# Block attention's head pairs inside the levels of the delta rule's inverse

## The edit

The order of the input projection's chunks is altered so that queries and keys of heads 0 to 3 come first, and two chunks (`in2(2)`) stand ahead of the levels. Scores, turns and outputs of the head pairs are put between and behind a level's two products; maxima (DVE) and exponentials (ACT) are put between the level steps of these engines. To free banks, both second products of a level go to the two halves of bank 2, and the outputs of four heads, both token tiles, share one bank (bank 0 for heads 0 to 3, bank 1 for heads 4 to 7), each half scaled when it is done. The root of the gated norm comes after the last pair.

```diff
-IN2_ORDER = [6, 7, 8, 9, 10, 11, 12, 4, 0, 1, 2, 3, 5, 13]
+IN2_ORDER = [6, 7, 8, 9, 10, 11, 12, 4, 0, 2, 1, 3, 5, 13]
+IN2_BANKS = (0, 7, 0, 7, 0, 7, 3, 4, 0, 7, 0, 7, 7, 7)
...
# ScalarE, tile 1
-            for h in range(0, MH, 2):
-                moba_exp(h)
-                moba_exp(h + 1)
-                if h == 2:
-                    act.wait_ge(y_ms, 5)
-                    nc.scalar.activation(ms2, ms2, ACT.Sqrt, bias=epsc, scale=1.0 / GD).then_inc(y_root, 1)
-                moba_turned(h)
-                moba_turned(h + 1)
+            level_out(1, 1)
+            level_out(1, 2)
+            moba_exp(0)
+            moba_exp(1)
+            level_out(1, 3)
+            in2_evac()
+            moba_turned(0)
+            moba_turned(1)
+            level_out(1, 4)
+            moba_exp(2)
+            moba_exp(3)
+            level_out(1, 5)
+            in2_evac()
+            moba_turned(2)
+            moba_turned(3)
+            level_out(1, 6)
+            moba_exp(4)
+            moba_exp(5)
+            in2_evac()
+            gu_out(1)
+            moba_turned(4)
+            moba_turned(5)
+            moba_exp(6)
+            moba_exp(7)
+            moba_turned(6)
+            moba_turned(7)
+            in2_evac()
+            act.wait_ge(y_ms, 5)
+            nc.scalar.activation(ms2, ms2, ACT.Sqrt, bias=epsc, scale=1.0 / GD).then_inc(y_root, 1)
...
# VectorE, tile 1
+            def moba_scaled(half):
+                hs = slice(4 * half, 4 * half + 4)
+                dve.wait_ge(moba_e, MH // 2 * (half + 1))
+                link(v.reciprocal(rz[:, :, hs], rz[:, :, hs]))
+                dve.wait_ge(moba_y, MH // 2 * (half + 1))
+                for t in range(NT):
+                    ins = v.tensor_tensor(Y2[:, t, 256 * half:256 * (half + 1)].rearrange("p (h e) -> p h e", h=4),
+                                          bank[half][:, 256 * t:256 * (t + 1)].rearrange("p (h e) -> p h e", h=4),
+                                          bc(rz[:, t, hs], 2, MD), ALU.mult)
+                return ins
...
+            a_out(1)
+            t_begin(1)
+            pt_out(1)
+            level_end(1, 1)
             moba_max(0)
             moba_max(1)
+            level_end(1, 2)
+            level_end(1, 3)
+            moba_max(2)
+            moba_max(3)
+            level_end(1, 4)
+            level_end(1, 5)
+            moba_max(4)
+            moba_max(5)
+            level_end(1, 6)
+            moba_max(6)
+            moba_max(7)
+            dve.wait_ge(u1_done, 2)
+            v.tensor_tensor(gU_of[1], gU_of[1], bank[2][:, :].rearrange("p (a b) -> p a b", a=4), ALU.subtract)\
+             .then_inc(pt_ready, 1)
+            moba_scaled(0)
...
             dve.wait_ge(u1_done, 3)
             link(v.tensor_copy(Y2[:, 1, 512:1024], bank[2][:, :]))
...
             v.memset(zr, 0.0).then_inc(y_ms, 1)
+            moba_scaled(1).then_inc(mix_ready, 1)
             dve.wait_ge(y_root, 5)
             link(v.reciprocal(ms2, ms2))
             gdn_scale(0)
             gdn_scale(1)
...
# TensorE
                     for r in BLOCKS:
-                        ins = mm(bank[5][r, cols], gW_of[c][r, h, :], gTTb_of[c][r, h, :], start=True, stop=True)
+                        ins = mm(bank[2][r, turned_cols], gW_of[c][r, h, :], gTTb_of[c][r, h, :], start=True, stop=True)
...
+            def moba_outputs(a):
+                pe.wait_ge(in2_out, N_GDN + (11, 13)[a // 2])
+                pe.wait_ge(moba_T_out, 2 * a + 2)
+                out = bank[a // 2]
+                for h in (2 * a, 2 * a + 1):
+                    cols = slice(h * MD, (h + 1) * MD)
+                    at = h % 4 * MD
+                    mm(out[:, at:at + MD], softT[:, h % 2, 0:P], mv[:, 0, cols], start=True, stop=True)
+                    for k in range(2):
+                        ins = mm(out[:, 256 + at:256 + at + MD], softT[:, h % 2, (1 + k) * P:(2 + k) * P], mv[:, k, cols],
+                                 start=k == 0, stop=k == 1)
+                    ins.then_inc(moba_y, 1)
...
+            in2(2)
+            query_keys(1)
             for s in range(1, LEVELS):
                 level_first(1, s)
+                if s == 1:
+                    moba_scores(0)
+                elif s in (3, 5):
+                    moba_turns((s - 3) // 2)
+                elif s in (4, 6):
+                    moba_outputs((s - 4) // 2)
                 level_second(1, s)
+                if s in (3, 5):
+                    moba_scores((s - 1) // 2)
                 in2(1)
+            moba_scores(3)
             solved(1)
-            query_keys(1)
+            moba_turns(2)
             in2(1)
             pe.wait_ge(uv_out, 3)
             for h in range(GH):
-                ins = mm(bank[3][:, h * P:(h + 1) * P], gwT[:, h, :], gS[:, h, :], start=True, stop=True)
+                ins = mm(bank[2][:, h * P:(h + 1) * P], gwT[:, h, :], gS[:, h, :], start=True, stop=True)
             ins.then_inc(u1_done, 1)
+            moba_outputs(2)
+            moba_turns(3)
             in2(1)
...
             pe.wait_ge(pt_ready, 3)
...
             ins.then_inc(u1_done, 1)
-            PAIRS = MH // 2
...
-            for a in range(PAIRS):
-                if a < 2:
-                    in2(1)
-                moba_turns(a)
-                if a + 1 < PAIRS:
-                    moba_scores(a + 1)
-                if a == 1:
-                    pe.wait_ge(y_ms, 5)
-                if a >= 1:
-                    moba_outputs(a - 1)
-            moba_outputs(PAIRS - 1)
+            moba_outputs(3)
```

More of the change, by code:

```diff
@@ L253, in in2_bank @@
 def in2_bank(i):
-    return 3 + AHEAD_CHUNKS.index(i) if i in AHEAD_CHUNKS else (0, 7)[i % 2]
+    return IN2_BANKS[i]
 def last_chunk_in(slot, before):
@@ L1377, in gu_out @@
                 if c == 1:
-                    nc.scalar.activation(gwT.rearrange("p a b -> p (a b)"), bank[3][:, :], ACT.Copy)
+                    nc.scalar.activation(gwT.rearrange("p a b -> p (a b)"), bank[2][:, :], ACT.Copy)
                 nc.scalar.activation(gU_of[c].rearrange("p a b -> p (a b)"), bank[1][:, :], ACT.Copy).then_inc(uv_out, 1)
@@ L1516, in _ @@
             in2_evac()
[L1517 to L1527, removed]
             def moba_exp(h):
@@ L1546, in moba_turned @@
                   .then_inc(moba_T_out, 1)
-            for h in range(0, MH, 2):
-                moba_exp(h)
-                moba_exp(h + 1)
-                if h == 2:
-                    act.wait_ge(y_ms, 5)
-                    nc.scalar.activation(ms2, ms2, ACT.Sqrt, bias=epsc, scale=1.0 / GD).then_inc(y_root, 1)
-                moba_turned(h)
-                moba_turned(h + 1)
-            in2_evac()
+            keys_by_token(1)
+            turned_a_out(1)
+            in2_evac()
+            values_by_token(1)
+            in2_evac()
[25 more added lines that the diff above has]
+            moba_turned(7)
+            in2_evac()
+            act.wait_ge(y_ms, 5)
+            nc.scalar.activation(ms2, ms2, ACT.Sqrt, bias=epsc, scale=1.0 / GD).then_inc(y_root, 1)
             for g in range(4):
@@ L2326, in level_end @@
             def level_end(c, s):
-                blocks4 = lambda b: b[:, 0:4 * HALF].rearrange("p (a b) -> p a b", a=4)
+                blocks4 = lambda n: bank[2][:, n * GH * HALF:(n + 1) * GH * HALF].rearrange("p (a b) -> p a b", a=4)
                 dve.wait_ge(t_done, (LEVELS - 1) * c + s)
@@ L2331, in level_end @@
                 if s == LEVELS - 1:
-                    v.tensor_scalar(gTT_of[c][0:HALF, :, HALF:P], blocks4(bank[5])[0:HALF], -1.0, None, ALU.mult)\
+                    v.tensor_scalar(gTT_of[c][0:HALF, :, HALF:P], blocks4(1)[0:HALF], -1.0, None, ALU.mult)\
                      .then_inc(t_in, 1)
@@ L2336, in level_end @@
                     level_mask(s + 2)
-                link(v.tensor_tensor(gT_of[c], gT_of[c], blocks4(bank[2]), ALU.subtract))
+                link(v.tensor_tensor(gT_of[c], gT_of[c], blocks4(0), ALU.subtract))
                 if s < LEVELS - 2:
-                    ins = v.tensor_tensor(gTTb_of[c], gTTb_of[c], blocks4(bank[5]), ALU.subtract)
+                    ins = v.tensor_tensor(gTTb_of[c], gTTb_of[c], blocks4(1), ALU.subtract)
                 else:
                     for r in BLOCKS:
-                        ins = v.tensor_tensor(gTT_of[c][r, :, r], gTTb_of[c][r], blocks4(bank[5])[r], ALU.subtract)
+                        ins = v.tensor_tensor(gTT_of[c][r, :, r], gTTb_of[c][r], blocks4(1)[r], ALU.subtract)
                 ins.then_inc(t_in, 1)
@@ L2495, in _ @@
             lnorm_scaled(1, 1)
[L2496 to L2503, removed]
             def moba_max(h):
@@ L2523, in gdn_scale @@
                 link(v.tensor_tensor(y, y, bc(rows[:, RW["gdn_g"]], 1, GH), ALU.mult))
+            def moba_scaled(half):
[12 more added lines that the diff above has]
+            level_end(1, 1)
             moba_max(0)
             moba_max(1)
+            level_end(1, 2)
```

(76 more changed lines are left out.)

## The program it belongs to

```python
mq, mk, mv, gqkv, gz, ga, gb = jnp.split(h @ w_in, offsets, axis=-1)
# block attention, own block only
s_own = jnp.einsum('bhqd,bhld->bhql', qc, k_own) * scale
s_own = jnp.where(kpos[None, :] <= qpos[:, None], s_own, -jnp.inf)
y_a = jnp.einsum('bhqkl,bhqkld->bhqd', softmax(s_own), v_own)
# gated delta rule, by chunks
A = jnp.where(strict, beta[..., :, None] * kk * decay, 0.0)
sol = lax.linalg.triangular_solve(eye + A, rhs, lower=True, unit_diagonal=True)
u = u_v_c - w_c @ state
o = q_dec_c @ state + qk_c @ u
o_b = rmsnorm(o_b, gdn_norm) * jax.nn.silu(gz)
x = x + jnp.concatenate([y_a, y_b], axis=-1) @ w_out
x = x + hierarchical_moe(rmsnorm(x, ffn_norm))   # 32 experts, 3 MB of weights each
```

## Where the time went without the edit

| what | value |
|---|---|
| median of 3 runs | 1300.15 us (1300.1 to 1303.42) |
| the profiled execution | 1299.99 us, span 1298.0 us, mean granted clock 0.976 |
| TensorE busy | 1145.8 us, 88% of the span |
| DVE / ACT busy | 782.8 us (60%) / 405.9 us (31%) |
| chain that ended last | PE 51%, DMA 29%, DVE 11%, ACT 4% |
| GB/s in seven slices of 32.45 us, from 974 us | 24, 195, 308, 274, 427, 425, 424 |

### Its profile

How to read it: one execution, slowest core, us unless ns; L and a number is a source line. 1 busy time by engine, 2 the same in 40 slices (tenths; PEclk the granted TensorE clock), 3 DMA queues, 4 the chain that set the end, 5 groups by cost and what they waited for, 6 DMA issues and landing times.

```text
span 1298.0 us, 16590 instructions
## 1 busy us (share of the span) xinstructions
PE 1145.8 (88%) x6014; PEld 714.7 (55%) x6014; DVE 782.8 (60%) x2091; ACT 405.9 (31%) x1134; POOL 297.4 (23%) x271
## 2 busy tenths in 40 slices
PE   6999999999988998868788998988999799867797
PEld 4887889755544554323344543444978785323342
DVE  4687877989667766677678888755631416211112
ACT  2313532345323343234223454323421513000012
POOL 0000000554434344334434444541020000000000
PEclk9999999999999999998999999999999799988999
DMA  9934465899999999999999999997470477999996
GB/s 381 380 132 163 178 239 199 342 423 420 422 421 421 421 421 421 420 422 417 423 414 405 384 422 420 421 421 323 204 301 24 195 308 274 427 425 424 426 421 260
DMA packets 63840, 453.15 MB, mean 349 GB/s; under 512 B 6928, under 2 KB 7312, under 8 KB 13968
## 3 DMA queue, kind: packets, MB, share of 16 engines
q0 software_dynamic: 36864, 268.45, 50.0%
q1 hardware_dynamic: 26464, 182.26, 34.8%
q10 hardware_dynamic: 432, 1.40, 0.3%
HBM read 451.03 MB, written 1.05 MB: 348 GB/s over the span
## 4 chain that ended last, share of the span: by engine, by line
PE 51%; DMA 29%; DVE 11%; ACT 4%; issue 3%; POOL 0%; SPq 0%; DVEq 0%; ACTq 0%
DMA wring<-uv_in,arena 20%; PE bank L3094 15%; PE bank L2931 5%; DMA wring<-moe_in 4%; DVE arena L2458 4%; PE bank L3541 3%; DMA arena<-uv_in,arena 3%; PE bank L3557 3%; PE bank L3161 3%; PE bank L3376 2%; PE bank L3499 2%; DMA arena<-moe_in 2%; PE bank L3527 2%; PE bank L3563 2%; PE bank L3055 2%
## 5 line engine op out<-in xcount | busy, mean ns | idle before, releaser
L3094 PE MATMUL bank<-wring,arena 128*128 128x512 f32 x512 | 248.1, 621 | 46.6 <-ACT arena L1238 43.4
L3094 PE MATMUL bank<-arena 128*128 128x512 f32 x512 | 235.7, 604 | 36.6 <-ACT arena L1238 32.8
L958 POOL DMA_INDIRECT arena<-uv_in,arena x128 | 152.6, 1192 | 386.2 <-DVE arena L2121 228.9
L2458 DVE CUSTOM_DVE_ANT_0 arena<-wring,arena 128x1024 f32<-128x1024 f32 x128 | 156.7, 1224 | 74.0 <-DMA wring<-uv_in,arena 67.4
L2458 DVE CUSTOM_DVE_ANT_0 arena<-arena 128x1024 f32<-128x1024 f32 x128 | 156.8, 1225 | 72.9 <-DMA arena<-uv_in,arena 66.6
L958 POOL DMA_INDIRECT wring<-uv_in,arena x128 | 136.8, 1069 | 212.6 <-PE bank L3094 202.1
L3094 PEld LDWEIGHTS bank<-arena 128*128 128x128 f32 x512 | 93.0, 191 | 152.3 <-issue 99.7
L3094 PEld LDWEIGHTS bank<-wring,arena 128*128 128x128 f32 x512 | 93.7, 197 | 147.5 <-issue 89.1
L1230 ACT ACTIVATE arena<-arena 128x2 f32<-128x2 f32 x127 | 26.0, 205 | 389.4 <-DVE arena L2458 388.4
L2931 PE MATMUL bank<-wring,arena 128*128 128x256 f32 x448 | 98.5, 379 | 0.0
L2931 PEld LDWEIGHTS bank<-wring,arena 128*128 128x128 f32 x448 | 84.4, 190 | 11.9 <-issue 0.8
(11 more groups left out here) (519 smaller groups left out, 1645.9 us busy)
## 6 DMA issues: line engine op xcount, KB each, us to landing
wring<-stream_in SPq DMA_DIRECT2D x67, 1024.0 KB, 9.2
wring<-moe_in SPq DMA_DIRECT2D x14, 2048.0 KB, 17.6
arena<-moe_in SPq DMA_DIRECT2D x12, 2048.0 KB, 18.3
arena<-moe_in SPq DMA_DIRECT2D x23, 1024.0 KB, 18.5
wring<-moe_in SPq DMA_DIRECT2D x12, 1024.0 KB, 16.2
arena<-stream_in SPq DMA_DIRECT2D x6, 1024.0 KB, 7.0
arena<-moe_in SPq DMA_DIRECT2D x7, 512.0 KB, 8.2
wring<-moe_in SPq DMA_DIRECT2D x5, 512.0 KB, 8.1
```

The lines of the kernel that those rows point to most:

```text
L958: pool.indirect_dma_start(G[j], None, uv_d, src).then_inc(gathered[j], 16)
L2458: v.tensor_tensor_reduce(out=junk, in0=G[j][:, 0:D], in1=h2[:, t, :], scale=1.0, scalar=0.0, op0=ALU.mult, op1=ALU.add, accum_out=dots[:, ...
L3094: ins = mm(bank[1 + 2 * tile + c][:, :], diag[:, j, :], G[j][:, D + c * 512:D + (c + 1) * 512], start=begins and j == 0, stop=False, skip_ ...
```

## Timing with the edit

New time over old: 0.9915, so faster.

The kernel after takes 1289.97 us (median of 4 runs, 1288.12 to 1292.53) against 1300.7 us of the kernel before in the same comparison: a ratio of 0.9915, 95% interval 0.9902 to 0.9927, 10.7 us between the medians. In the profiled executions the span fell from 1298.0 to 1287.0 us.

The account below looks back on a forecast made before the run. TensorE was taken to bound the stretch; its 26.4 us before the output projection become 14.9 (8.7 less 3.0, plus 9.2 of DVE tail), with 0.7 for new waits: gain about 11 us, so 1289 us, 1285 to 1294.

Parts of the forecast that it names:

- The forecast that the pieces fill the levels' waits and that the pairs' chains hide under the projection: Tile 1's levels: pairs' short products fill TensorE's 0.5 us wait a level; DVE and ScalarE chains run under projection halves.
- The forecast sum: Stretch before the output projection: 26.4 us become 14.9, with 0.7 for new waits, a gain of about 11 us.
- The start of the projection: Output projection, at 1043.75 us before: 14.9 us plus 0.7 for new waits replace the 26.4 us from 1017.35.
- short products: TensorE work kept ahead of tile 1's last delta-rule product: three turns 2.5, two scores 1.8, three outputs 4.4; 8.7 us.
- filled waits: TensorE's waits in tile 1's levels, filled by the pairs' products: some 3.0 us off the 8.7.
- new waits: Waits the new order might add in the stretch before the output projection: 0.7 us allowed.
- tail behind the delta rule's last product: DVE's copy, square, sum 2.1, head scaling 0.8, reciprocal and scalings 3.0, gates 1.29, transposes and start 2.0: 9.2 us.
- the gain should reach the end: Expert stage: the saturated stream starts from events that all move forward, so the gain of about 11 us arrives whole.
- The old clock: Behind the old levels: granted clock falls, later transposes take 1.07 and 1.54 us instead of 0.88; remaining work counted at full.
- The late expert loads: Loads waiting for the delta rule's end start 14 us later; 15 MB need 36 us, in by about the output projection's end.

## Afterwards

### Why the time came out as forecast, and where two steps missed

**The main cause.** The order of the work is the whole gain. With the head pairs put back behind the levels, and the banks, chunk order and halved scaling of the new kernel kept, the kernel took 1302.3 us against 1301.9 before (ratio 0.9997). At the start of the output projection the new order is 12.4 us ahead (1031.35 against 1043.75 us). This has two parts, taken apart by filling TensorE's idle time with unread products, that is products whose results nothing uses. In the old order that moved the projection's start from 1043.75 to 1038.36 us and the time to 0.9951 of before: 5.4 us were the price of the lower clock. From there to the new order with the largest wait of its own filled (1030.44 us) lie 7.9 us, which are the order itself. The new kernel gives 0.9 us of the sum back, as its own clock dips too: 5.4 + 7.9 - 0.9 = 12.4.

**What the 7.9 us are.** In the old order the four pairs ran alone, and TensorE waited for the chain of maxima, exponentials and copies: 3.62 and 2.19 us before two of the pairs' transposes. In the new one that chain runs under half chunks of projection of 3.7 us, and TensorE is busy for all 17.8 us from 1005 to 1022.8. Beside this the pieces inside the levels fill ScalarE's hand-over of 0.48 us. Moved behind each level's second products, with nothing else changed, they let five such waits return and the delta rule's last products came 2.57 us later. Against both stands a longer tail: the gated heads' norm now has only the last pair's outputs beside it (1.3 us of TensorE), and TensorE waits 1.13 and 3.03 us for VectorE.

One piece of the old chain is no work of the pairs. In the wait of 3.62 us ScalarE spent 1.28 us on loading a table before the third pair's exponentials. These are rows of ScalarE in the old kernel:

```profile
1018.61 0.30 ACT L1553 ACTIVATE arena<-arena,const 128x8 f32<-128x8 f32 x1
...
1021.12 1.28 ACT L1535 ACT_TABLE_LOAD   x1
1022.41 0.37 ACT L1535 ACTIVATE arena<-bank,arena 128x128 f32<-128x128 f32 x1
```

The first row is the root of the gated norm, which stood between the exponentials of two pairs. The new kernel takes it behind the last pair; its table load (1.28 us at 1020.56) ends there before the sums that the root waits for are ready (1024.0). So part of the 7.9 us may be the root's place rather than the overlap. The maxima of the third pair were ready at 1020.7 and 1022.0 us, so that without the load these exponentials could have ended about 1.2 us earlier, by an estimate from these rows. No run moved the root alone; the run with the order put back moved it back as well.

**The forecast that the pieces fill the levels' waits and that the pairs' chains hide under the projection** was right in mechanism. The forecast sum, 10.8 us of gain, came out at 10.7 between the medians. That it came so close is in part luck: the start of the projection was forecast 1.6 us too late, and 1.4 us of the gain there did not reach the end.

**The start of the projection.** The forecast counted from 1017.35 us, where the old kernel turned its second pair: 8.7 us of short products less 3.0 of filled waits, 0.7 for new waits and 9.2 of tail behind the delta rule's last product, 15.6 us in all. It was 14.0 us. The last product ended 4.3 us behind that mark, where 6.4 were forecast. No new waits came between 950 us and that product: VectorE's maxima of a pair (2.7 us) and ScalarE's exponentials (about 1.7 us) were done before TensorE asked for them. More waits went than the 3.0 us that were counted: five of the six in the levels, and two behind them, of 0.78 us (at 1005.49) and 0.30 us (at 1017.35). And the short products took 8.1 us. The tail was 9.65 us instead of 9.2. Its last transposes took 1.99 us, and 1.15 us when unread products filled the wait before them and the clock stayed up: the clock put 0.84 us on, and the rest was 0.4 us shorter than forecast.

**The step "the gain should reach the end"** held only for 11.0 of the 12.4 us, by the spans of the two profiled executions (1298.0 and 1287.0 us; the spans of the new kernel's four lie between 1286.3 and 1290.5). The sum took the new kernel's work at the full clock. But its tail left TensorE idle for 3.1 us, the granted clock stood at 0.56 and 0.82 in the stretches behind, and the start of the projection took 14.82 instead of 13.98 us. That is 0.84 of the missing 1.4. From there the shift is 11.56 us at the first routing product (1057.66 to 1046.10) and about the same at the first expert. It is 11.0 after the third long wait for expert weights (1205.64 to 1194.62), which itself takes 25.06 us in the new kernel and 25.04 in the old one: the stream of weights moved as a whole. Where the last 0.5 us went was not settled.

**The old clock was in the sum, but without a price.** The forecast named the fall of the granted clock, took the 26.4 us from the second pair's transposes to the projection as measured, and the work that stays at the full clock. So it counted the 5.4 us of clock without saying that they were as large as the two waits together (5.8 us). The total was right for that reason; an engineer who had priced the two waits alone would have found half of it.

**The late expert loads** cost nothing that the runs show. The first two experts' loads are issued at 1021.72 instead of 1008.45 us, but the next two 12.5 us earlier. These are the issues of the loads in the old kernel, and then in the new one:

```profile
1008.45 0.33 SPq L859 DMA_DIRECT2D arena<-moe_in  x1
...
1041.86 0.33 SPq L859 DMA_DIRECT2D arena<-moe_in  x1
```

```profile
1021.72 0.33 SPq L860 DMA_DIRECT2D arena<-moe_in  x1
...
1029.39 0.33 SPq L860 DMA_DIRECT2D arena<-moe_in  x1
```

And these are stretches of the old kernel, with the granted clock, the transfers' share and their GB/s as the last three numbers, and then one of the new kernel:

```profile
1008.00:1027.00 19.00, 15.08 (x103) 12.59 (x102) 10.09 (x28) 10.04 (x31) 0.00 (x0) 0.94 0.82 332
1027.00:1042.00 15.00, 12.23 (x51) 10.64 (x52) 6.57 (x15) 5.57 (x15) 0.00 (x0) 0.51 0.00 1
1042.00:1064.00 22.00, 21.92 (x112) 18.80 (x111) 1.38 (x2) 3.65 (x6) 0.00 (x0) 1.00 0.98 401
1064.00:1076.00 12.00, 12.00 (x65) 8.91 (x63) 1.68 (x5) 1.65 (x5) 0.73 (x3) 1.00 0.34 120
```

```profile
1021.00:1057.00 36.00, 31.84 (x162) 26.50 (x161) 9.26 (x17) 4.78 (x11) 0.00 (x0) 0.95 0.96 399
```

The old kernel's transfers stood still for 15 us between the second and the third expert (1 GB/s) and were two thirds idle from 1064 to 1076. In the new one the same loads follow each other at 399 GB/s from 1021 to 1057 us. So the later start took idle time of the transfers, not time of the end. The rate in the expert stage is 425 GB/s in both, over 80 us from 1130 us in the old kernel and from 1119 in the new one. The Trainium skill, Perfetto Trace Analysis, section Roofline, gives about 435 GB/s for one core's 16 DMA engines together; the 425 GB/s of these stretches agree with a stage at that ceiling.

### What to carry to other kernels

A chain of short products that wait for other engines belongs under long independent products of the same kernel, and its small pieces between two products that wait for each other; here the two and the moved root were worth 7.9 us, 2.6 of them inside the levels. Look into the chain for what is no part of it, such as the table load of 1.28 us that one root between two exponentials brought. Price an idle stretch of TensorE with the slow rows behind it: two waits of 5.8 us together cost 5.4 us more in clock, and cheap unread products in the waits show that share before anything is reordered. Look at the new tail as well, since what used to be hidden beside the old chain (here the gated heads' norm) can become the next wait.

### What the runs showed of the hardware

The granted clock of the kernel before was 1.00 while TensorE idled from 1020.6 to 1024.2 us, and 0.55, 0.50, 0.50 and 0.63 in the four stretches after it, though TensorE was busy in all 5.4 us of the first and 7.22 of the 7.3 us of the last. 0.50 of full is the lower of its two levels, 1.2 GHz against 2.4. One wait of 3.6 us, with a second of 2.2 us behind it, was thus followed by slow rows over some 17 us: the clock was still 0.50 between 1040.8 and 1041.5 us. In the new kernel, where TensorE was busy without a break after its wait of 3.0 us, the stretches behind it showed 0.56 over 1.9 us and 0.82 over 4.7 us, and the next 1.00. Whether the second wait or the short products kept the clock down for so long in the old kernel, no run here separated. With unread products in the waits of the old kernel, none longer than 0.98 us in the rows of those places, the clock stayed at 1.00 throughout; with the new kernel's wait filled it stayed at 1.00 too, past the wait of 1.13 us that was left. The Trainium skill, TensorE: Matmul & The Clock Gate, Part 1, says that "the default state is throttled, and activity releases the throttle", with the same two levels; the fall behind the wait and the clock held by unread work agree with it.

The unread products cost no time that can be seen where they stood: the third pair's transposes began at 1024.32 us with them and at 1024.19 without.
